# Order of VectorE's work in a DeltaNet head: cross-block copies against the sum of directions, key matrices against the first states

**Profiler page.** The page is one execution under the profiler, slowest core; times in us unless marked ns, Lnnn a source line. Parts: engine busy times, 40 slices in busy tenths (PEclk is TensorE's granted clock), DMA queues, the critical chain, the costliest instruction groups (busy, mean ns, idle before and its releaser), DMA issues.

```text
span 2268.3 us, 32846 instructions
## 1 busy us (share of the span) xinstructions
PE 2081.0 (92%) x13021; PEld 1610.6 (71%) x13021; DVE 1602.2 (71%) x1700; ACT 1163.5 (51%) x1127; POOL 184.6 (8%) x223
## 2 busy tenths in 40 slices
PE   6999999998998999877999999999999999999980
PEld 4566767777555887755888887778787777778760
DVE  1555566656556434358898989888989898888964
ACT  3333333332334222325677767777777777677751
POOL 1111111110000000001000101010110101010002
PEclk8999999999999999868999999999999999999995
DMA  4111111110121234235999999999999999999965
GB/s 115 29 38 39 39 39 39 39 29 2 33 57 33 66 97 151 108 132 217 336 392 370 378 370 364 370 357 379 365 381 363 376 365 363 365 374 373 368 242 195
DMA packets 164498, 495.96 MB, mean 219 GB/s; under 512 B 11895, under 2 KB 85751, under 8 KB 131607
## 3 DMA queue, kind: packets, MB, share of 16 engines
q1 hardware_dynamic: 152887, 452.72, 55.1%
q0 software_dynamic: 6912, 25.17, 2.9%
q10 hardware_dynamic: 4608, 16.78, 1.8%
HBM read 473.66 MB, written 20.97 MB: 218 GB/s over the span
## 4 chain that ended last, share of the span: by engine, by line
PE 45%; DVE 22%; DMA 21%; ACT 6%; issue 5%; SPq 0%; DVEq 0%; POOL 0%; POOLq 0%; ACTq 0%
PE ps L647 43%; DMA arena<-in_w_gate_up_dram 14%; DVE w L2049 12%; DMA arena<-in_w_down_dram 6%; ACT w L1504 5%; DVE xs L2256 1%; DVE arena L2128 1%; DVE xgT L2141 1%; PE ps L1053 1%; DVE actT L2145 1%; DVE arena L1772 0%; DVE arena L2159 0%; DMA xs<-in_x_dram 0%; DMA arena<-expert_rows,pos 0%; DVE arena L1783 0%
## 5 line engine op out<-in xcount | busy, mean ns | idle before, releaser
L2049 DVE TENSOR_TENSOR w<-arena,w 128x2048 fp32r<-128x2048 f32 x384 | 870.2, 2285 | 137.4 <-ACT w L1504 136.6
L1504 ACT ACTIVATE w<-arena 128x2048 fp32r<-128x2048 f32 x384 | 734.4, 1917 | 339.9 <-DMA arena<-in_w_gate_up_dram 204.7
L647 PE MATMUL ps<-w,xgT 128*128 128x512 f32 x3072 | 725.2, 394 | 2.5 <-DVE w L2049 2.0
L647 PEld LDWEIGHTS ps<-w,xgT 128*128 128x128 f32 x3072 | 572.7, 189 | 143.7 <-issue 17.0
L647 PE MATMUL ps<-arena 64*64 64x64 f32 (+5 forms) x6048 | 605.9, 276 | 16.5 <-DVE arena L1790 10.7
L647 PEld LDWEIGHTS ps<-arena 64*64 64x64 f32 (+3 forms) x6048 | 416.8, 154 | 191.5 <-issue 160.9
L647 PE MATMUL ps<-w,actT 128*128 128x512 f32 x1536 | 365.9, 396 | 28.6 <-DVE w L2049 12.9
L647 PEld LDWEIGHTS ps<-w,actT 128*128 128x128 f32 x1536 | 287.4, 190 | 95.1 <-DVE w L2049 20.8
L588 POOL TENSOR_TENSOR waited<-ones 128x1 f32<-128x1 f32 x65 | 59.6, 916 | 1498.5 <-PE ps L1154 1010.9
L1331 ACT ACTIVATE arena<-ps 128x512 f32<-128x512 f32 x40 | 23.9, 597 | 159.6 <-PE ps L647 159.6
L1987 DVE TENSOR_TENSOR cols_lo<-arena,cols_hi 128x1024 fp32r<-128x1024 f32 (+1 forms) x32 | 34.7, 1092 | 81.0 <-ACT cols_hi L1453 81.0
(11 more groups left out here) (273 smaller groups left out, 1848.8 us busy)
## 6 DMA issues: line engine op xcount, KB each, us to landing
arena<-in_w_gate_up_dram SPq DMA_DIRECT2D x256, 1024.0 KB, 7.1
arena<-in_w_down_dram SPq DMA_DIRECT2D x128, 1024.0 KB, 7.1
arena<-in_w_in_dram SPq DMA_DIRECT2D x60, 512.0 KB, 5.4
expert_rows<-arena ACTq DMA_DIRECT2D x32, 512.0 KB, 8.3
arena<-in_w_branch_b_dram SPq DMA_DIRECT2D x8, 512.0 KB, 6.1
arena<-in_w_out_dram SPq DMA_DIRECT2D x2, 2048.0 KB, 7.7
xs<-in_x_dram SPq DMA_DIRECT2D x4, 512.0 KB, 5.4
arena<-in_w_branch_a_dram SPq DMA_DIRECT2D x8, 256.0 KB, 5.6
```

The lines of the kernel that those rows point to most:

```text
L647: return nc.tensor.matmul(o, lhsT, rhs, start=start, stop=stop, **kw)
L1504: A(w_hl[b][0], w_raw[b], ACT.Copy).then_inc(s(f"hi_ready{b}"), 1)
L2049: V.tensor_tensor(w_hl[b][1], w_raw[b], w_hl[b][0].bitcast(F32), ALU.subtract)\
```

**Starting point.**

| what | value |
|---|---|
| time, median of 3 runs (lowest, highest) | 2265.87 us (2259.64, 2270.41) |
| the profiled execution, its time and its span | 2270.07 us, 2268.3 us |
| mean granted clock of TensorE over the span | 0.961 |
| TensorE, VectorE, ScalarE, GpSimd busy, share of the span | 92%, 71%, 51%, 8% |
| stretch 368 to 430 us (one head): TensorE, VectorE, ScalarE, GpSimd busy | 58.81, 37.22, 21.00, 6.99 us |
| granted clock in that stretch | 1.00 |
| TensorE idle for the cross-block copies (L1783), 180 to 540 us | 8.9 us in 6 times |
| VectorE idle ahead of the key scalars (L1715), 180 to 540 us | 21.0 us in 6 times |
| VectorE idle ahead of the first states (L1810), 100 to 560 us | 5.8 us in 8 times |
| key matrices of one head (from 439.49 us): 8 operations, then 2 | 2.15 us, 1.28 us |

**Task.**

```python
def reference(x, ...):
    h = rms_norm(x, norm1_w)
    qa, ka, va, qkv_b, z_b, a_f, a_b, b_f, b_b, gate_a, gate_b = split(h @ w_in)
    y_a = dilated_attention_branch(qa, ka, va)
    y_b = gated_deltanet_branch(qkv_b, z_b, a_f, a_b, b_f, b_b, ...)     # 8 heads of 128
    x = x + (sigmoid(gate_a) * (y_a @ w_branch_a) + sigmoid(gate_b) * (y_b @ w_branch_b)) @ w_out
    x = x + moe_ffn(rms_norm(x, norm2_w), ...)                           # top 4 of 32 experts
    return rms_norm(x, norm_f_w)

def gated_deltanet_branch(...):
    # conv, silu, l2-normalised q and k, then one scan per direction
    o_f = gated_delta_rule_chunked(q, k, v, g_f, beta_f)
    o_b = flip(gated_delta_rule_chunked(flip(q), flip(k), flip(v), flip(g_b), flip(beta_b)))
    return rms_norm(o_f + o_b, norm_w) * silu(z)

def gated_delta_rule_chunked(q, k, v, g, beta):
    # a_mat = strict(k beta k^T * decay); T = (1 + a_mat)^-1; per chunk:
    v_new = u_i - w_i @ state          # u, w = T @ (v beta), T @ (k beta exp(g))
    o_i = qd_i @ state + qk_i @ v_new
    state = state * gl_i + kd_i^T @ v_new
```

**Change tried.** Two calls trade places with their neighbours in VectorE's `head(h)`. The key matrices of head h are formed ahead of copying the first state and the first output of head g. The cross blocks of head h are copied out of PSUM ahead of the sum of the directions of head g. No operation is added or taken away, and no other engine's list is changed.

```diff
                 if h:
                     new_values(g, 0)
+                key_matrices(h)
+                if h:
                     state_and_out(g, 0)
-                key_matrices(h)
                 values_and_query_scale(h)
...
                 cross_in(h)
+                cross_out(h)
                 if h:
                     sum_of_directions(g)
-                cross_out(h)
```

**Effect.** New time over old: 1.0029, so close to no change.

| | before | after |
|---|---|---|
| time, median of 20 runs each (lowest, highest) | 2267.76 us (2259.17, 2276.58) | 2273.97 us (2265.68, 2281.87) |
| ratio, 95% interval | | 1.0029 [1.0016, 1.0043] |
| span of the profiled execution | 2268.3 us | 2275.3 us |
| from the first cross copies (L1783) to the last sum (L1824) | 572.15 - 122.35 = 449.80 us | 579.63 - 123.23 = 456.40 us |
| from that last sum to the end of the span | 1696.15 us | 1695.67 us |

The kernel became 0.29% slower, 6.2 us by the medians. The trace has 6.60 us of it in the heads, and nothing after them: attention, merge and experts just move back.

What follows compares the result with a forecast made beforehand. Where the change acts, the prediction took TensorE as the bound, stopping only where a hand-off comes late. Its terms gave 2265.9 + 10.5 + 1 = 2277 us, likeliest 2275 us, range 2263 to 2281.

Steps and rivals of the forecast that it cites:

- Copies ahead of the sum gain 0.4 us a head: End of a head: cross copies put ahead start at about 429.7 us instead of 430.09, gaining 0.4 us per head.
- The sum meets GpSimd's masks and they alternate: Head boundary: the sum's three operations alternate with GpSimd's products; new values 1.8 us late, TensorE loses 1.75 us, six times: 10.5.
- One microsecond more in the last scan: After the last head: the sum stands ahead of the last head's new values, costing about 1 us.
- Key matrices neither gain nor lose: During TensorE's half projection: key matrices take 3.35 us; backward state copied 4.8 us after new values, wanted at 5.1.
- GpSimd might give way once or twice: Sum against masks: GpSimd may yield to VectorE once or twice, making the likeliest time 2275 us instead of 2277.
- the likelier class: Whole kernel: time within 0.5% of before, chance 0.58, against 0.40 for slower and 0.02 for faster by over 0.5%.
- The best case: Head boundary: GpSimd gives way to all three operations, the sum fits into 3.50 us, 7 x 0.4 us gained: 2263 us.

**Why the prediction was right, and where its size was off.**

**The main cause, shown.** The kernel became 0.29% slower because the three two-input operations of the sum of directions were moved onto the stretch where GpSimd multiplies its masks. There the second and third took 1.64 us instead of 0.69. The key scalars came 1.65 us later after the transposes of the keys, and the new values 1.60 us later (7.46 instead of 5.86 us). TensorE's weight loads, which already waited 0.4 us for the new values, waited 2.0. A head (the pitch, from its transposes of the keys to those of the next head) took 62.69 us instead of 61.56, and 62.70 us with the cross copies alone moved ahead of the sum. When GpSimd's masks were made to wait until the three operations were done, with all else as after the change, the pitch fell to 61.23 us and the time to 2266.12 us, against 2265.61 of the kernel before.

**Copies ahead of the sum gain 0.4 us a head: right but for the last head.** The copies came 0.44 us sooner (first to second head: 61.08 instead of 61.52 us). In the last head it was more than the prediction counted: TensorE forms no decays for a next head there, so the cross products end sooner. TensorE's wait for the last copies fell from 2.25 to 0.96 us, so these copies had waited 1.3 us for the sum.

**The sum meets GpSimd's masks and they alternate: right, with the size off.** This is the term that was mis-sized: a loss of 1.75 us at each of six boundaries, 10.5 us. The prediction let GpSimd's product and VectorE's operation follow one another entirely, and so had the new values 8.17 us after the sum starts. Measured: 7.58 us, 0.59 us less. Most of it lies in the two pairs of product and operation, from the end of the first operation to the end of the third: 3.84 us predicted, 3.36 measured. A pair took 1.68 us, the spacing of the second and third operation and of the products. By their own spacing in the trace before (1.23 and 0.72 us) the two would take 1.95, so about 0.27 us of them overlap. That TensorE had no time to spare there was right: of the 1.60 us by which the new values came late, 1.57 reached the next head. Less the 0.44 us of the copies, the loss of a head was 1.13 us, as the pitch shows. At the sixth boundary, that of the last head, the new values came 1.6 us late too; 1.3 us of it reached the end of the head, and the copies that came 1.3 us sooner made up for it. So the six boundaries cost 5.2 us, not 10.5: 3.1 us less at five of them, 1.75 less at the sixth, and 0.44 less in the first head, whose copies came sooner while no sum met the masks ahead of it.

The Trainium skill, page "SBUF — State Buffer", section "SBUF: two separate sides", says that a VectorE operation with two SBUF inputs and a GpSimd operation that reads SBUF share a pair of ports under an exclusive lock, held for the whole instruction. The lengthened rows on both engines agree with a lock by whole instructions in kind; by the measured 1.68 us a pair, the two are not exclusive over their full recorded lengths, and the measurement decides.

**One microsecond more in the last scan: about right.** The sum stood before the last head's first new values; the last scan took 26.79 us from cross copies to sum instead of 25.43, 1.36 us more, and 26.56 us in the trace with the masks held back. The sum met no GpSimd work there: its three operations took 0.69 us each.

**Key matrices neither gain nor lose: right.** With the key matrices alone moved ahead of the first states, the pitch was 61.55 us and the stretch from the first cross copies to the last sum took 449.76 us, against 449.80. Copying the states 2.56 us later cost nothing, since TensorE was at its half projection. But one weight load already started 0.15 us late, so a longer block would probably not have gone unnoticed; no run tried one.

**The sum.** Seven steps from cross copies to cross copies add up to -0.44 + 5 x 1.13 + 0.0 = 5.2 us, the last scan adds 1.36: 6.6 us in the trace, 6.2 by the medians. The terms of the forecast added up to 11.5 us (2277 us), and the likeliest time was put 2 us lower, at 2275, because GpSimd might give way once or twice. The measured median of 2273.97 us lies inside the range of 2263 to 2281 and in the likelier class, within 0.5%. That it lies 1 us from the likeliest time is in part luck. GpSimd gave way at none of the six boundaries: one of its products got in between the first and the second operation and one between the second and the third. And the kernel before, 2265.87 us by the three runs that the forecast started from, had a median of 2267.76 over twenty. The best case, 2263 us, counted seven gains of 0.4 us and left out the last scan: with the masks held back, and so with nothing in the way of the sum, the stretch from the first cross copies to the last sum was 2.1 us shorter in the trace, not 2.8, and the time was 2266.12 us, the same as before within the noise.

**What to carry to other kernels.**

An idle stretch of VectorE isn't free for any operation. Look first at what GpSimd does in it, and at how long VectorE's small two-input operations take there: 0.93 us for eight columns was the warning that could be read in the profile before (a like operation that started just ahead of a product took 0.15 us, with the masks held back). A short copy that TensorE waits for may go ahead of a long sum only if the sum still fits behind it; here it fitted alone, and not beside the masks.

**What the runs showed of the hardware.**

- VectorE's `tensor_tensor` of two SBUF operands alternated with GpSimd's `tensor_tensor` where both had several to do: at none of the six boundaries did either engine get two in a row, and both became slower (0.69 to 1.64 us, and 1.27 to 1.71 us).
- Not every operation in SBUF waited. A `tensor_reduce` over 512 columns took 0.69 us in the middle of a 1.71 us product, a `reciprocal` 0.18 us; a float32 `tensor_scalar` of four or eight columns, 0.17 us alone, took 0.40, 0.67 and 1.20 us and ended with the product. The same operation reading PSUM (new values, 0.35 us) kept its length beside GpSimd's gate masks.
- Such a short `tensor_scalar` kept its length where it started just ahead of a product: at 441.08 us, 0.02 us ahead of one, it took 0.16 us, and at 433.77 us, again 0.02 us ahead of one, with the masks held back, 0.16 us.
